# Gated-delta chunk recurrence of a hybrid decoder trunk: row sums of squares on ScalarE, and another order of transposes, gates and the last state update

### Which function is being tuned?

```
def step(s, inp):
    q_i, qk_i, u_i, w_i, k_i, gl = inp
    v_new = u_i - jnp.einsum('bhck,bhkv->bhcv', w_i, s)
    o = jnp.einsum('bhck,bhkv->bhcv', q_i, s) + jnp.einsum('bhij,bhjv->bhiv', qk_i, v_new)
    s = s * gl[..., None, None] + jnp.einsum('bhck,bhcv->bhkv', k_i, v_new)
    return s, o
...
o = rmsnorm(o, norm_w) * jax.nn.silu(z.reshape(b, t, GDN_HEADS, GDN_DV).astype(jnp.float32))
return o.reshape(b, t, GDN_VAL).astype(h.dtype) @ w_out, new_buf, s
```

### What does the change do?

The sums of squares per head are no longer taken by a DVE reduction: ACT squares the four heads of a chunk one by one, with the sum of each row accumulated by the same instruction, and `output_norm(c)` follows `evacuate(c)` at once. On PE the transposes of chunk 0 move ahead of the state update of turn 2, those of chunk 1 to the end of turn 2; the transposes of chunk 2 come before the tails, four of the six groups of tails come next, then the transposes of chunk 3, then the last two groups. The tails use other banks. On DVE the gates of chunks 0, 1 and 2 move forward and the last state addition goes behind the gate of chunk 3. POOL's and SP's programs are as before.

```
-        TL_BANKS = (4, 5, 0, 1, 6, 2)
+        TL_BANKS = (0, 1, 6, 2, 6, 2)
...
                     query_state(c)
-                    if c == 3:
-                        output_columns(1)
+                    if c == 2:
+                        output_columns(0)
                     pe.wait_ge(v_ok, count.seen(v_ok))
                     if c < 3:
                         state_update(c)
+                        scores(c)
                         if c == 2:
-                            output_columns(0)
-                        scores(c)
+                            output_columns(1)
                     else:
                         scores(c)
                         state_update(c)
...
-                for n in range(6):
+                def conv_tails(ns):
+                    for n in ns:
...
                 output_columns(2)
+                conv_tails(range(4))
                 output_columns(3)
+                conv_tails(range(4, 6))
                 pe.wait_ge(o_ok, count.seen(o_ok, 4))
                 linear(lambda k: A(4)[:, k, :], D, x_upd, None)
...
                 def evacuate(c_):
                     ac.wait_ge(od_mm, count.seen(od_mm))
-                    act(osq(c_), ps[6 + c_ % 2][:], ACT.Square).then_inc(osqr_ok, count.up(osqr_ok))
+                    for hh in range(4):
+                        cut = slice(hh * P, (hh + 1) * P)
+                        last = nc.scalar.activation(osq(c_)[:, cut], ps[6 + c_ % 2][:, cut], ACT.Square, accum_out=oss(c_)[:, hh:hh + 1])
+                    last.then_inc(ac_step, count.up(ac_step))
...
                 def output_norm(c_):
-                    ac.wait_ge(oss_ok, count.seen(oss_ok))
+                    ac.wait_ge(ac_step, count.own(ac_step))
...
-                evacuate(0)
-                for c_ in range(1, 4):
+                for c_ in range(4):
                     evacuate(c_)
-                    output_norm(c_ - 1)
-                output_norm(3)
+                    output_norm(c_)
...
-                def row_squares(c_):
-                    dv.wait_ge(osqr_ok, count.seen(osqr_ok))
-                    nc.vector.tensor_reduce(oss(c_), osq(c_).rearrange("p (h v) -> p h v", h=4), AX.X, ALU.add).then_inc(
-                        oss_ok, count.up(oss_ok))
...
+                for c_ in range(1, 4):
+                    dv.wait_ge(ws_mm, count.seen(ws_mm))
+                    if c_ == 1:
+                        dv.wait_ge(u_ev, count.seen(u_ev, 4))
+                    tt(VK[:, c_], VK[:, c_], mats(2), ALU.subtract).then_inc(v_ok, count.up(v_ok))
+                    if c_ == 2:
+                        gate_columns(0)
                     if c_ < 3:
-                        row_squares(c_ - 1)
-                row_squares(3)
-                gate_columns(1)
+                        next_state(c_)
+                    if c_ == 2:
+                        gate_columns(1)
+                gate_columns(2)
                 dv.wait_ge(orn_ok, count.seen(orn_ok, 4))
                 ot = orow(3).rearrange("p (h v) -> p h v", h=4)
                 tt(ot, mats(7), bc(orn(3), P, 2), ALU.mult).then_inc(ol_ok, count.up(ol_ok))
-                gate_columns(2)
                 gate_columns(3)
+                next_state(3)
                 residual(3 * j)
```

More of the change, by code:

```diff
@@ L1140, in gdn @@
                 count.seen(s_ok)
-                for n in range(6):
[L1143 to L1148, removed]
+                def conv_tails(ns):
+                    for n in ns:
+                        b = TL_BANKS[n]
+                        pe.wait_ge(*last_read[b])
+                        for r in range(4):
+                            last = tp(ps[b][0:3 + NS, r * P:(r + 1) * P], tail[:, 4 * n + r, :])
+                        last.then_inc(tl_mm, count.up(tl_mm))
+                        last_read[b] = tl_ev, count.expect(tl_ev)
                 output_columns(2)
+                conv_tails(range(4))
                 output_columns(3)
+                conv_tails(range(4, 6))
                 pe.wait_ge(o_ok, count.seen(o_ok, 4))
@@ L2587, in gdn, with next_state @@
                 copy(S6[1][:, 4:8, :], mats(5)).then_inc(s_ok, count.up(s_ok))
[L2588 to L2595, removed]
+                def next_state(c_):
                     dv.wait_ge(sp_mm, count.seen(sp_mm))
```

### What does the profiler show before the change?

How to read it: one execution, slowest core, us unless ns; L and a number is a source line. 1 busy time by engine, 2 the same in 40 slices (tenths; PEclk the granted TensorE clock), 3 DMA queues, 4 the chain that set the end, 5 groups by cost and what they waited for, 6 DMA issues and landing times.

```text
span 1736.0 us, 39386 instructions
## 1 busy us (share of the span) xinstructions
PE 1671.9 (96%) x17277; PEld 1559.4 (90%) x17277; DVE 972.2 (56%) x1618; ACT 795.2 (46%) x1487; POOL 232.3 (13%) x293
## 2 busy tenths in 40 slices
PE   7999999999999999998999999999999999899997
PEld 6998779999896999996886987899998998799997
DVE  6965537754556477435251354477448946457653
ACT  5754336643545366333322213466336644356533
POOL 6005221000110100011003130200000025210000
PEclk8999999999999999998999999999999999999999
DMA  7941336555643655544323000555557521265650
GB/s 206 270 147 35 87 121 192 193 195 172 217 149 120 196 182 194 179 129 139 128 89 110 16 3 9 151 190 186 181 170 229 187 79 51 77 200 188 199 172 26
DMA packets 244959, 250.21 MB, mean 144 GB/s; under 512 B 15937, under 2 KB 238687, under 8 KB 244703
## 3 DMA queue, kind: packets, MB, share of 16 engines
q1 hardware_dynamic: 237040, 224.74, 41.0%
q0 software_dynamic: 7440, 22.86, 4.5%
q10 hardware_dynamic: 308, 0.10, 0.0%
HBM read 229.75 MB, written 18.32 MB: 143 GB/s over the span
## 4 chain that ended last, share of the span: by engine, by line
PE 92%; DVE 4%; ACT 2%; issue 1%; POOL 0%; DMA 0%; SPq 0%; DVEq 0%
PE ps L724 90%; PE ps L728 2%; DVE tri L2258 1%; DVE hn L2266 1%; ACT acts L1711 1%; DVE acts L2266 0%; DVE hn L2258 0%; DVE st L2258 0%; DMA acts<-in_x_sample_dram 0%; ACT w_mlstm L1711 0%; ACT w_gdn L1711 0%; POOL tri L3200 0%; DVE mixer_lo L2258 0%; ACT acts L2019 0%; DVE st L2266 0%
## 5 line engine op out<-in xcount | busy, mean ns | idle before, releaser
L2258 DVE TENSOR_TENSOR w_mlp<-ring,w_mlp 128x1024 fp32r<-128x1024 f32 x256 | 311.3, 1224 | 159.4 <-ACT w_mlp L1711 153.5
L1711 ACT ACTIVATE w_mlp<-ring 128x1024 fp32r<-128x1024 f32 x256 | 268.8, 1053 | 245.5 <-PE ps L724 212.8
L724 PE MATMUL ps<-hn_split,w_mlp 128*128 128x264 f32 x3072 | 374.1, 284 | 0.0
L724 PEld LDWEIGHTS ps<-hn_split,w_mlp 128*128 128x128 f32 x3072 | 372.3, 188 | 0.5
L724 PE MATMUL ps<-h_split,w_mlp 128*128 128x264 f32 x3072 | 372.3, 283 | 0.0
L724 PEld LDWEIGHTS ps<-h_split,w_mlp 128*128 128x128 f32 x3072 | 371.6, 188 | 0.0
L724 PE MATMUL ps<-acts,ring 128*128 128x264 f32 (+2 forms) x960 | 220.5, 391 | 2.9 <-DVE acts L2266 2.9
L724 PEld LDWEIGHTS ps<-acts,ring 128*128 128x128 f32 (+2 forms) x960 | 179.3, 188 | 39.3 <-issue 3.7
L724 PE MATMUL ps<-gdn_hi,w_gdn 128*128 128x264 f32 x1024 | 195.7, 290 | 7.1 <-DVE mixer_lo L2258 7.0
L1711 ACT ACTIVATE tri<-ps 128x264 f32<-128x264 f32 (+4 forms) x186 | 81.8, 441 | 223.6 <-PE ps L724 222.4
L724 PEld LDWEIGHTS ps<-gdn_hi,w_gdn 128*128 128x128 f32 x1024 | 163.0, 191 | 10.8 <-issue 8.9
(11 more groups left out here) (379 smaller groups left out, 1918.5 us busy)
## 6 DMA issues: line engine op xcount, KB each, us to landing
ring<-in_ffn_w_dram SPq DMA_DIRECT2D x128, 1024.0 KB, 5.2
ring<-in_gdn_w_in_dram SPq DMA_DIRECT2D x32, 1024.0 KB, 5.9
ring<-in_ml_w_in_dram SPq DMA_DIRECT2D x12, 1024.0 KB, 5.4
ring<-in_rw_w_rkv_dram SPq DMA_DIRECT2D x12, 1024.0 KB, 4.9
st<-in_state_gdn_S_dram POOLq DMA_DIRECT2D x2, 4096.0 KB, 23.0
ring<-in_gdn_w_out_dram SPq DMA_DIRECT2D x8, 1024.0 KB, 5.1
out_gdn_S_s_dram<-st SPq DMA_DIRECT2D x16, 512.0 KB, 3.7
st<-in_state_mlstm_C_dram POOLq DMA_DIRECT2D x1, 4096.0 KB, 20.3
```

The lines of the kernel that those rows point to most:

```text
L724: return nc.tensor.matmul(out, lhsT, rhs, start=start, stop=stop)
L1711: return nc.scalar.activation(out, in_, f, bias=bias, scale=scale)
L2258: return nc.vector.tensor_tensor(out, in0, in1, op)
```

### How long did it take before?

| what | us |
|---|---|
| median of three runs | 1741.06 |
| lowest and highest of the three | 1740.56, 7785.73 |
| the profiled execution | 1738.0 |
| its span, first to last instruction | 1736.0 |
| time around the span in that execution | 2.0 |

### What did the forecast say?

PE waits about 6.0 us per layer, mostly in a ping-pong with DVE. Its new order, laid end to end, gains 5.73 us per layer, 11.5 for both: 1741.06 - 11.5 = 1729.6 us, range 1726.0 to 1735.5.

### What happened to the run time?

The kernel now needs 0.78% less time.

| | before | after |
|---|---|---|
| median of 20 executions, us | 1741.2 | **1730.37** |
| lowest of them, us | 1737.66 | 1723.68 |
| highest of them, us | 7785.73 | 1743.41 |
| the profiled execution, us | 1738.0 | 1742.97 |
| its mean granted clock | 0.990 | 0.981 |

The ratio of after to before is 0.9922, with a 95% interval from 0.9897 to 0.9947. That is 9 to 18 us, and the forecast of 1729.6 us lies 0.8 us from the median. The 7785.73 us are a single execution, of which no trace was kept; the next highest before is 1759.42. It says nothing against the change, so the reading goes by the stretch that the change touches.

What follows compares the result with a forecast made beforehand.

Steps and rivals of the forecast that it cites:

- The sum: Layers 0 and 3, ahead of the output projection: PE's waits removed, 5.73 us gained per layer, 11.5 us for both.
- the forecast 220.80: Layer 0: the output projection starts at 220.80 instead of 226.53.
- The squares: ACT's accumulated squares of 128 columns: 0.25 us each, about 1.0 per chunk; high end 0.60 each, 2.4 per chunk.
- With dear squares 10.2 are gained: Squares at 0.60 us each delay chunk 3's transposes: 5.1 us per layer left, 10.2 gained in all, kernel 1730.9 us.
- The fits: Five places between the solves and the projection where inputs arrive in time by only some 0.2 us.
- All three fit, by 0.2 us each: DVE's state addition of turn 3 and gates of chunks 0 and 1 end in time, by 0.2 us each.
- The tails should wait for nobody: Sign in the new trace: PE's tails start without waiting for another engine.
- The first rival: The close fits miss and half the gain is lost: 5.75 us left, kernel 1735.3 us; chance 0.11.
- The last state addition: DVE's last state addition (1.29 us) leaves the path to the projection.
- Later losses: Rival: something after the projection, such as the stream of weights, takes the gain back, 1741.1 us; chance 0.05.
- The low clock at the projection: Rival: the projection runs at 1.2 GHz for 20 us per layer, losing 8.0; kernel 1745.6 us; chance 0.02.
- the 0.4 that the prediction took: Each microsecond at clock 0.50 loses 0.4, from 6 records in 2 us instead of 10.

Runs made afterwards that it cites:

- run 3: The changed kernel with the four accumulated squares of every chunk taken twice, one set behind the other; stretch 17.96 and 17.95 us, against 17.49.
- run 5: The changed kernel with the last state addition moved from behind the gate of chunk 3 to ahead of the gate of chunk 2; stretch 18.11 us.
- run 7: The changed kernel with the first group of four tails moved from the end to the head of turn 2; stretch 17.59 us, median 1730.96 us.
- run 1: The kernel before with ACT's accumulated squares and without DVE's four reductions, PE's order as before; stretch 21.81 us in both layers, against 23.43 before.
- run 4: The changed kernel with all six groups of tails behind the transposes of chunk 3; stretch 19.51 us in both layers.
- run 8: The changed kernel with the first tails at turn 2, chunk 3 scaled before the gate of chunk 2 and transposed into bank 7; 17.11 and 17.12 us, median 1728.7.
- run 9: The changed kernel with DVE scaling chunk 3 ahead of the gate of chunk 2, and chunk 3 transposed into bank 7; stretch 17.45 us.

### Why was the prediction right, step by step?

**The sum.** Forecast 5.73 us per layer, measured 5.94 and 5.92, together 11.86 us. The medians differ by 10.8, inside the interval of 9 to 18. The profile of the changed kernel starts the stretch 0.39 us earlier (202.71 for 203.10), so the forecast 220.80 is 220.41 in its time; the projection came at 220.20. That the median came within 0.8 us is in part luck, since executions scatter by 20 us; the stretch is the better test of the sum. The 0.21 us in between come from two terms that were a little too large. Transposes that are followed by tails take 0.50 from start to start (216.35 to 216.85) and not 0.59; the rows do not show why. Sixteen tails take 1.74 (216.85 to 218.59), 0.109 each and not 0.116. The 0.116 was misread: 2.79 is the length of the old row to its modelled end, not a distance from start to start. The row that follows it in the old trace gives 220.64 to 223.27, 2.63 for 24, or 0.110 each:

```profile
223.27 0.60 PE L728 MATMUL ps<-ident,acts 128*128 128x128 f32 x4
```

The other distances came as they were read: transposes 0.58 (209.06 to 209.64), scores 1.02 (210.74 to 211.76), key and query product 1.90 (212.34 to 214.24), state update 1.09 (215.26 to 216.35). Laying an engine's new order end to end with start-to-start distances of the old rows was good to 0.2 us in 17.5.

**The squares.** Taken at 0.25 each, between 0.24 and 0.60; the first two of those shown start 0.25 apart (203.10 to 203.35), although each shows an ACTIVATE of 0.27 and a read of 0.20. The two overlap with those of the next square, so the sum of durations would have misled. That the price decides only at chunk 3 was right too: run 3 lost nothing at the others. "With dear squares 10.2 are gained" put the loss at 0.6 us per layer for 1.4 us of delay, so 0.8 were to be swallowed; run 3 shows 0.47 for 1.17, so 0.7 were.

**The fits.** "All three fit, by 0.2 us each" held. The addition of turn 3 ends at 210.85 + 1.28 = 212.13, needed at 212.34; behind the gates of chunks 0 and 1 DVE still waits 0.23 and 0.16 us for PE. The scaling of chunk 3 ends at 217.84 + 0.68 = 218.52, needed at 218.59: this one fits by 0.07 only. The last group of tails has nothing to spare: ACT's fourth copy ends at 219.51, and the weight loads of these tails, at 219.56, had waited 0.16 us for it. "The tails should wait for nobody" thus missed by a little. This cost nothing, since the projection waited for the last gate. The first rival, that half of the gain is lost at such places, is refuted by the 0.4 us of waiting in the stretch; but runs 5 and 7 show that it was near, since 0.6 us of DVE's work more, or 0.4 of PE's less, turn up as waits of 0.44 and 0.26 ahead of the last transposes.

**The last state addition.** Costed at nothing behind the last gate; run 5 shows 0.62 us for a place ahead of the last two gates. Nothing in the projection waited for it.

**Later losses.** Refuted by the table above, to within its 3.5 us.

**The low clock at the projection.** It did not come with the new end: in all ten profiles that have it, with 28 or 32 transposes and tails ahead of the projection, the granted clock is 1.00 in both stretches and over both projections. It did come once in the old order, in run 1: the projection of layer 0 began at 0.50, and the first 5 us lost 1.65 us to the clock (5 x 0.33). The other three projections in the old order, two of the kernel before and the second of run 1, kept 1.00. The Trainium skill, "TensorE: Matmul & The Clock Gate", Part 4: PE-mode transpose, says that transposes do not count as PE work for the clock in the same way. By that rule a low clock was to be feared here; one of the 24 projections shows it, with the same transposes and waits ahead of it as one that kept 1.00. Why it fell in that one is not shown.

**What was underestimated.** The scatter of whole executions. I took 3 us from the profiled one; the 20 executions of the changed kernel run from 1723.68 to 1743.41. The range held the median, but 6 of the 20 lie outside of it, the profiled one by 7 us. Also, what each part gives was not asked for in the prediction; the runs show that, added in the order above, the new end carries most (3.48 of 5.94), which the words "row sums of squares" in the title of the change do not suggest.

### What carries over to other kernels?

Where two engines hand work to and fro and one of them waits at each turn, lay the waiting engine's program end to end with start-to-start distances, then ask at each place whether its input is there: here that sum gave the gain within 0.2 us per layer, and the places that fit barely tell where the next limit is. Work without a consumer nearby (here tails and the last state addition) belonged into or behind such waits (runs 4 and 5), and two chains of even length had to be shortened together (runs 7 to 9). Judge an edit of a few us by the length of the stretch it touches; the time of the whole run scattered here by more.

### What was not expected?

The same work in layer 2 took 42.17 us in one execution of the changed kernel and 23.34 us in another. First the profiled execution of the changed kernel; the rows are the first matmuls after a wait of PE and the first ones behind the stretch, and then the busy time by stretch and one group of the stretch (line, engine, operation, count, busy time, mean ns, idle time):

```profile
928.04 1.31 PE L724 MATMUL ps<-ids,tri 64*64 64x64 f32 x32 [2.18 <-issue]
...
970.21 1.91 PE L724 MATMUL ps<-acts 64*64 64x128 f32 x32
```

```profile
930.00:950.00 20.00, 20.00 (x107) 12.85 (x106) 1.97 (x4) 2.99 (x5) 3.25 (x3) 0.50 0.23 52
950.00:970.00 20.00, 20.00 (x128) 12.97 (x129) 0.00 (x0) 2.98 (x5) 1.82 (x2) 0.50 0.24 53
```

```profile
L724 PE MATMUL ps<-ident,st 128*128 128x128 f32 x63 | 16.2, 439 | 0.0
```

Then run 10, the same kernel again, from and to the same matmuls:

```profile
933.65 1.15 PE L724 MATMUL ps<-ids,tri 64*64 64x64 f32 x32 [2.18 <-issue]
...
956.99 1.92 PE L724 MATMUL ps<-acts 64*64 64x128 f32 x32
```

```profile
930.00:950.00 20.00, 17.82 (x192) 12.13 (x190) 4.42 (x7) 3.75 (x7) 6.30 (x5) 1.00 0.40 107
```

At 0.50, the level of 1.2 GHz, the work took 18.83 us longer than at 1.00, 2.4 GHz (42.17 - 23.34). A microsecond at the low level so lost about 0.45, near the 0.4 that the prediction took from two stretches with different work in them.

In all twelve profiles PE waits 2.18 us at this place; in four of them the clock then fell, for 40 us in the changed kernel and in runs 3 and 5, and for about 10 us in run 9. The changed kernel is among both kinds, so the wait alone does not decide it, and neither does the change alone. Whether the change makes it more frequent stays open, as there is one profile of the kernel before; of the 20 executions before, 4 took 1755 to 1760 us, and of the 20 after, 3 took 1741 to 1744, and where the clock was low in those without a trace is not known.

During the 40 us PE was busy without a gap, and the clock did not come back there. 16.2 us of that time are products of the state with the identity, which L724 runs as plain matmuls and not as the transposes of L728; that they kept the clock low is not shown, since the other eight profiles run the same ones at 1.00. What makes the clock fall in one execution and not in the next stays open; the runs held nothing to tell. The price is plain: 18.8 us for the 40 us, more than the change gains.
